# Own projection, retention and mLSTM attention of a bidirectional hybrid layer in one block, with weight pieces by heads

### What does this kernel compute?

```python
def group_norm(h, g):
    hf = h.astype(F32)
    mu = jnp.mean(hf, -1, keepdims=True)
    var = jnp.mean(jnp.square(hf - mu), -1, keepdims=True)
    y = (hf - mu) * lax.rsqrt(var + EPS)
    B, T, H, D = h.shape
    return y.reshape(B, T, H * D) * g.astype(F32)

...

def retention_scan(q, k, v, log_gamma, s0):
    idx = jnp.arange(CHUNK, dtype=F32)
    lg = log_gamma.astype(F32)[:, None]
    diff = idx[:, None] - idx[None, :]
    mask = diff >= 0
    intra = jnp.where(mask, jnp.exp(lg[:, :, None] * jnp.where(mask, diff, 0.0)), 0.0)
    inter = jnp.exp(lg * (idx + 1.0))
    to_end = jnp.exp(lg * (CHUNK - 1.0 - idx))
    chunk_decay = jnp.exp(lg[:, 0] * CHUNK)

    def step(s, xs):
        qi, ki, vi = xs
        sc = jnp.einsum('bhtd,bhsd->bhts', qi, ki) * intra
        o = jnp.einsum('bhts,bhse->bhte', sc, vi) + jnp.einsum('bhtd,bhde->bhte', qi, s) * inter[..., None]
        s_new = s * chunk_decay[:, None, None] + jnp.einsum('bhsd,bhse->bhde', ki * to_end[..., None], vi)
        return s_new, o

    s_fin, oc = lax.scan(step, s0.astype(F32), (to_chunks(q), to_chunks(k), to_chunks(v)))
    return from_chunks(oc), s_fin

def mlstm_scan(q, k, v, log_i, log_f, C0, n0, m0):
    causal = jnp.tril(jnp.ones((CHUNK, CHUNK), bool))

    def step(carry, xs):
        C, nv, m = carry
        qi, ki, vi, li, lf = xs
        b = jnp.cumsum(lf, -1)
        log_inter = b + m[..., None]
        log_intra = jnp.where(causal, b[..., :, None] - b[..., None, :] + li[..., None, :], -jnp.inf)
        m_t = jnp.maximum(log_inter, jnp.max(log_intra, -1))
        w_inter = jnp.exp(log_inter - m_t)
        w_intra = jnp.exp(log_intra - m_t[..., None])
        sc = jnp.einsum('bhtd,bhsd->bhts', qi, ki) * w_intra
        num = jnp.einsum('bhts,bhse->bhte', sc, vi) + jnp.einsum('bhtd,bhde->bhte', qi, C) * w_inter[..., None]
        den = jnp.sum(sc, -1) + jnp.einsum('bhtd,bhd->bht', qi, nv) * w_inter
        h = num / jnp.maximum(jnp.abs(den), jnp.exp(-m_t))[..., None]
        b_end = b[..., -1]
        log_w_end = b_end[..., None] - b + li
        m_new = jnp.maximum(b_end + m, jnp.max(log_w_end, -1))
        decay = jnp.exp(b_end + m - m_new)
        w_end = jnp.exp(log_w_end - m_new[..., None])
        C_new = C * decay[..., None, None] + jnp.einsum('bhs,bhsd,bhse->bhde', w_end, ki, vi)
        n_new = nv * decay[..., None] + jnp.einsum('bhs,bhsd->bhd', w_end, ki)
        return (C_new, n_new, m_new), h

    xs = (to_chunks(q), to_chunks(k), to_chunks(v), to_chunks(log_i), to_chunks(log_f))
    (C_f, n_f, m_f), hc = lax.scan(step, (C0.astype(F32), n0.astype(F32), m0.astype(F32)), xs)
    return from_chunks(hc), C_f, n_f, m_f

def mixer(h, init, latent, w_in, conv_w, ret_decay_logit, mlstm_gate_bias, ret_gn_g, mlstm_gn_g, w_out):
    B, T, _ = h.shape
    s_ret0, C0, n0, m0 = init
    proj = h @ w_in
    cuts = [W_RET, 2 * W_RET, 3 * W_RET, 4 * W_RET, 4 * W_RET + 2 * W_ML, 4 * W_RET + 3 * W_ML, 4 * W_RET + 4 * W_ML]
    rq, rk, rv, rg, mqk, mv, mo, mgate = jnp.split(proj, cuts, axis=-1)

    rq = rq.reshape(B, T, H_RET, HD_RET)
    rk = rk.reshape(B, T, H_RET, HD_RET) * (HD_RET ** -0.5)
    if latent:
        rq, rk = axial_rope(rq), axial_rope(rk)
    q = jnp.transpose(rq.astype(F32), (0, 2, 1, 3))
    k = jnp.transpose(rk.astype(F32), (0, 2, 1, 3))
    v = jnp.transpose(rv.reshape(B, T, H_RET, HD_RET).astype(F32), (0, 2, 1, 3))
    log_gamma = jax.nn.log_sigmoid(ret_decay_logit.astype(F32))
    o_f, s_f = retention_scan(q, k, v, log_gamma[0], s_ret0[:, 0])
    o_b, s_b = retention_scan(flip_t(q), flip_t(k), flip_t(v), log_gamma[1], s_ret0[:, 1])
    o_ret = o_f + flip_t(o_b)
    ret_y = group_norm(jnp.transpose(o_ret, (0, 2, 1, 3)), ret_gn_g) * jax.nn.silu(rg.astype(F32))

    mqk = jax.nn.silu(centred_conv(mqk, conv_w))
    mq, mk = jnp.split(mqk, 2, axis=-1)
    q = jnp.transpose(mq.reshape(B, T, H_ML, HD_ML).astype(F32), (0, 2, 1, 3))
    k = jnp.transpose(mk.reshape(B, T, H_ML, HD_ML).astype(F32), (0, 2, 1, 3)) * (HD_ML ** -0.5)
    v = jnp.transpose(mv.reshape(B, T, H_ML, HD_ML).astype(F32), (0, 2, 1, 3))
    gates = mgate.astype(F32).reshape(B, T, N_DIR, 2, H_ML) + mlstm_gate_bias.astype(F32)
    gates = jnp.transpose(gates, (2, 3, 0, 4, 1))
    log_i = gates[:, 0]
    log_f = jax.nn.log_sigmoid(gates[:, 1])
    h_f, C_f, n_f, m_f = mlstm_scan(q, k, v, log_i[0], log_f[0], C0[:, 0], n0[:, 0], m0[:, 0])
    h_b, C_b, n_b, m_b = mlstm_scan(flip_t(q), flip_t(k), flip_t(v), flip_t(log_i[1]), flip_t(log_f[1]),
                                    C0[:, 1], n0[:, 1], m0[:, 1])
    h_ml = h_f + flip_t(h_b)
    ml_y = group_norm(jnp.transpose(h_ml, (0, 2, 1, 3)), mlstm_gn_g) * jax.nn.sigmoid(mo.astype(F32))

    out = jnp.concatenate([ret_y, ml_y], -1).astype(h.dtype) @ w_out
    new_state = (jnp.stack([s_f, s_b], 1), jnp.stack([C_f, C_b], 1),
                 jnp.stack([n_f, n_b], 1), jnp.stack([m_f, m_b], 1))
    return out, new_state

def layer(x, cond, init, latent, w_ada, b_ada, norm1_g, norm2_g, w_in, conv_w, ret_decay_logit,
          mlstm_gate_bias, ret_gn_g, mlstm_gn_g, w_out, w_ff1, w_ff2):
    mod = (jax.nn.silu(cond) @ w_ada + b_ada)[:, None, :]
    sh1, sc1, g1, sh2, sc2, g2 = jnp.split(mod, 6, axis=-1)
    h = rms_norm(x, norm1_g) * (1 + sc1) + sh1
    a, st = mixer(h, init, latent, w_in, conv_w, ret_decay_logit, mlstm_gate_bias, ret_gn_g, mlstm_gn_g, w_out)
    x = x + g1 * a
    h = rms_norm(x, norm2_g) * (1 + sc2) + sh2
    f = jnp.square(jax.nn.relu(h @ w_ff1)) @ w_ff2
    x = x + g2 * f
    return x, st
```

### Which lines change?

`own_projection` and `attention` become one block, `own_mixer`. Its weights come in 32 pieces of 128 x 1024 elements: eight for the values, each a quarter of the contraction for all 512 columns, accumulated over four pieces in PSUM; then key and query of one retention head after the other; then key, query and output gate of one mLSTM head after the other; then the four retention gates. ScalarE rounds a piece and VectorE takes the remainder, two pieces ahead, in a ring of five. A head's scores, weights, outputs, norm and transposition stand at fixed places between the products of later pieces, and the sums of the mLSTM state between the products of the retention pieces. Outputs have tokens on partitions and features along the free dimension. The mLSTM values have a 129th column of ones, so the sum of the weights comes out of the same matmul as the numerator; the norm works with per-partition scalars, and the result is transposed back. Rows of the mLSTM gates are spread over the partitions by a DMA through DRAM, not by matmuls with `sel`. Sigmoids are written with tanh. VectorE, not GpSimd, multiplies the queries with their decays. One barrier, and the second block's loads of tables behind it, are gone.

```diff
@@ -136,6 +136,7 @@
         keep_sems = {name: whole.sem(f"{name}_stored") for name in OUTS}
         s = {"kml": nc.dram_tensor("mlstm_keys", [TILES, P, W], F32).ap(),
              "sret": nc.dram_tensor("retention_states", [P, 2, HEADS, HD], F32).ap(),
+             "rows": nc.dram_tensor("gate_rows", [HEADS, 2, 2, OWN], F32).ap(),
              "vml": nc.dram_tensor("mlstm_values", [TILES, P, HEADS * AUG], F32).ap()}
         keep = {
             "stored": keep_sems,
@@ -155,21 +156,9 @@
                 keep["wg_raw"] = wg_raw
             keep["wg"] = c2.enter_context(nc.sbuf_tensor("wg", [P, 2, KT * NG + P - NG], F32R))
             other_tokens(nc, a, s, keep, out)
-            with ExitStack() as c3:
-                def sb3(name, shape):
-                    return c3.enter_context(nc.sbuf_tensor(name, shape, F32))
-                for name in ("qr", "kr", "qm", "km", "gr", "gm"):
-                    keep[name] = sb3(name, [P, HEADS, OWN])
-                for name in ("vr", "vm"):
-                    keep[name] = sb3(name, [P, STILES, W])
-                keep["sml"] = sb3("sml", [P, 2, HEADS, AUG])
-                keep["row4"] = sb3("row4", [G, 4, OWN])
-                keep["ucol"] = sb3("ucol", [P, STILES, G])
-                own_projection(nc, a, s, keep, out)
-                keep["first_raw"] = ctx.enter_context(nc.sbuf_tensor("first_raw", [P, FIRST, KT, P], F32, side="right"))
-                keep["first_loaded"] = ctx.enter_context(nc.semaphore("first_loaded"))
-                attention(nc, a, s, keep)
+            keep["first_raw"] = ctx.enter_context(nc.sbuf_tensor("first_raw", [P, FIRST, KT, P], F32, side="right"))
+            keep["first_loaded"] = ctx.enter_context(nc.semaphore("first_loaded"))
+            own_mixer(nc, a, s, keep, out)
         output_mlp(nc, a, s, keep, out)
...
+def own_mixer(nc, a, s, keep, out):
+    PIECES = ([("rv", q) for q in range(4)] + [("mv", q) for q in range(4)]
+              + [(b, h) for h in range(HEADS) for b in ("rk", "rq")]
+              + [(b, h) for h in range(HEADS) for b in ("mk", "mq", "mo")] + [("rg", h) for h in range(HEADS)])
+    BLOCKS = ("rk", "rq", "mk", "mq", "mo", "rg")
+    TAKE, RET, ML = 2 * HEADS, 2 * HEADS, 4 * HEADS
+    RING, AHEAD, KV_RING, V_RING = 5, 2, 3, 2
     CHUNKS = 4
     CK = KT // CHUNKS
     BATCH = TILES // 2
+    STATES = TAKE + 1
+    TINY = 1e-38
...
+        w = m.sb("w", [P, RING, 2, D], F32R)
...
+        acc = m.ps("acc", [P, 3, 512])
         aux = m.ps("aux", [P, 512])
+        sc = m.ps("sc", [P, 2, 512])
+        num = m.ps("num", [P, 2, 512])
...
+        ret_out = acc[:, 2, 0:STILES * P].rearrange("p (c e) -> p c e", c=STILES)
+        ml_out = num[:, :, 0:STILES * AUG].rearrange("p d (c e) -> p d c e", c=STILES)
...
+            def load_piece(n):
+                kind, i = PIECES[n]
+                if n >= RING:
+                    sp.wait_ge(done, n - RING + 1)
+                if kind in ("rv", "mv"):
+                    src = a["w_in"][RV if kind == "rv" else MV, :, 2 * i:2 * i + 2, :].rearrange("p k n -> p (k n)")
+                else:
+                    src = a["w_heads"][BLOCKS.index(kind), i]
+                sp.dma_start(w_raw[:, n % RING, 1, :], src).then_inc(w_loaded[n % RING], 16)
...
+            def split_weights(n):
+                act.wait_ge(w_loaded[n % RING], 16 * (n // RING + 1))
+                act.activation(w[:, n % RING, 0, :], w_raw[:, n % RING, 1, :], ACT.Copy).then_inc(w_hi, 1)
...
+            def sum_state(g):
+                if g == 0:
                     pe.wait_ge(cols_read, 3)
+                    pe.wait_ge(val_read, 2 * STILES)
+                else:
+                    pe.wait_ge(state_step, 2 * g)
+                for v in tiles_of(g):
+                    i = min(v, TILES - 1)
+                    first, final = sum_ends(v)
+                    pe.wait_ge(kv_loaded[i % KV_RING], 32 * (i // KV_RING + 1))
+                    pe.wait_ge(vw_ready, v + 1)
+                    for h in range(HEADS):
+                        last = pe.matmul(num[:, h // 2, h % 2 * AUG:(h % 2 + 1) * AUG], keys[:, i % KV_RING, h * HD:(h + 1) * HD],
+                                         vw[:, v % V_RING, h, :], start=(first and h % 2 == 0), stop=final, skip_group_check=True)
+                    last.then_inc(kv_done, 1)
...
+            def retention(h):
+                pe.wait_ge(weighed, STILES * (h + 1))
+                pe.wait_ge(qd_ready, 2 * h + 2)
+                if h:
+                    pe.wait_ge(normed, h)
+                else:
+                    pe.wait_ge(sret_ready, 1)
+                    pe.wait_ge(cols_read, 3)
+                for c in range(STILES):
+                    dst = acc[0:rows_of(c), 2, c * P:(c + 1) * P]
+                    for i in range(STILES):
+                        n = rows_of(i)
+                        pe.matmul(dst, aret[0:n, h % 2, i, corner(c)], vr[0:n, i, h * HD:(h + 1) * HD], start=(i == 0), stop=False)
+                    for d in range(2):
+                        last = pe.matmul(dst, qdec[:, h % 2, d, corner(c)], sret[:, d, h, :], start=False, stop=(d == 1))
+                last.then_inc(out_done, 1)
+            def mlstm(h):
+                pe.wait_ge(weighed, STILES * (HEADS + h + 1))
+                pe.wait_ge(qw_ready, 2 * h + 2)
+                if h:
+                    pe.wait_ge(summed, HEADS + h)
+                else:
+                    pe.wait_ge(flagged, 1)
+                    pe.wait_ge(ones_ready, 1)
+                for d in range(2):
+                    for c in range(STILES):
+                        dst = ml_out[0:rows_of(c), d, c, :]
+                        pe.matmul(dst, qw[:, h % 2, d, corner(c)], smf[:, d, h, :], start=True, stop=False)
+                        tiles = range(c + 1) if d == 0 else range(c, STILES)
+                        for i in tiles:
+                            n = rows_of(i)
+                            last = pe.matmul(dst, wts[0:n, h % 2, d, i, corner(c)], vm[0:n, i, h, :], start=False, stop=(i == tiles[-1]))
+                last.then_inc(out_done, 1)
...
+            def flip(u):
+                pe.wait_ge(normed, u + 1)
+                if u < HEADS:
+                    bank = sc[:, 1, :]
+                    pe.wait_ge(weighed, STILES * (u + 1) + 2)
+                else:
+                    bank = acc[:, 2, :]
+                    if u > HEADS:
+                        pe.wait_ge(o_ready, u - HEADS)
+                for c in range(STILES):
+                    n = rows_of(c)
+                    last = pe.transpose(bank[:, corner(c)], hs[0:n, u % 2, c, :], keep["ident"][0:n, 0:n])
+                last.then_inc(flipped, 1)
...
+            for n, (kind, j) in enumerate(PIECES):
+                slot = n % RING
+                pe.wait_ge(w_lo, n + 1)
+                if kind in ("rv", "mv"):
+                    if n == 4:
+                        pe.wait_ge(zeroed, 3)
+                    for i in range(STILES):
+                        rows = rows_of(i)
+                        last = product(pe, value_bank(n, i)[0:rows, :], 2,
+                                       lambda c, e: hT[:, c, 2 * j + e, 1 + i * P:1 + i * P + rows],
+                                       lambda c, e: w[:, slot, c, e * W:(e + 1) * W], first=(j == 0), final=(j == 3))
+                else:
+                    if n - 2 >= TAKE:
+                        pe.wait_ge(*read_of(n - 2))
+                    else:
+                        pe.wait_ge(val_read, STILES)
+                    last = product(pe, acc[:, n % 2, 0:OH], KT, lambda c, e: w[:, slot, c, e * P:(e + 1) * P], lambda c, e: hT[:, c, e, 0:OH])
+                last.then_inc(done, 1)
+                if n == TAKE - 1:
+                    rows_to_columns()
+                if kind == "rq" or (kind in ("rk", "mk") and n > RET and n <= ML):
+                    exchange(n - 1)
                 for h in range(HEADS):
+                    if n == RET + 4 + 2 * h:
+                        score(h, 2)
+                if 0 <= n - STATES < SUMS:
+                    sum_state(n - STATES)
+                for h in range(HEADS):
+                    if n == RET + 3 + 2 * h:
+                        score(h, 0)
+                        score(h, 1)
+                    if n == RET + 4 + 2 * h:
+                        retention(h)
+                    if n == ML + 3 + 3 * h:
+                        for i in range(STILES):
+                            score(HEADS + h, i)
+                    if n == ML + 4 + 3 * h:
+                        mlstm(h)
+                    if n == RET + 6 + 2 * h:
+                        flip(h)
+                    if n == ML + 6 + 3 * h:
+                        flip(HEADS + h)
...
+            def split_weights(n):
+                dve.wait_ge(w_hi, n + 1)
+                dve.tensor_tensor(w[:, n % RING, 1, :], w_raw[:, n % RING, 1, :], w[:, n % RING, 0, :].bitcast(F32), ALU.subtract
```

(147 more changed lines are left out.)

1215 lines of the change are left out of this document (488 added, 727 removed).

### What does the profiler show before the change?

How to read it: one execution, slowest core, us unless ns; L and a number is a source line. 1 busy time by engine, 2 the same in 40 slices (tenths; PEclk the granted TensorE clock), 3 DMA queues, 4 the chain that set the end, 5 groups by cost and what they waited for, 6 DMA issues and landing times. The chain is left out here.

```text
span 1063.5 us, 13913 instructions; the slowest of 8 cores (1039.7 to 1063.5 us)
## 1 busy us (share of the span) xinstructions
PE 924.5 (87%) x5494; PEld 827.6 (78%) x5494; DVE 563.2 (53%) x1074; ACT 368.2 (35%) x588; POOL 96.9 (9%) x51
## 2 busy tenths in 40 slices
PE   1757899999999997758799695999979899999996
PEld 1547798989898987658798593477769899999995
DVE  4766555555565657644568543432245666774432
ACT  2462433324342422354423203421023465543330
POOL 1000000000000000016544500200000000000000
PEclk9977999999999998969898776775659899999998
DMA  8961414141414140266425713000017367555431
GB/s 258 311 200 58 125 41 125 41 125 41 125 41 125 42 131 31 73 192 185 145 87 151 166 61 130 1 1 1 0 44 241 101 221 255 158 175 158 149 112 45
DMA packets 72544, 124.21 MB, mean 117 GB/s; under 512 B 8096, under 2 KB 49824, under 8 KB 71840
## 3 DMA queue, kind: packets, MB, share of 16 engines
q1 hardware_dynamic: 67968, 115.27, 35.6%
q10 hardware_dynamic: 4512, 8.07, 2.7%
HBM read 113.03 MB, written 10.15 MB: 116 GB/s over the span
## 5 line engine op out<-in xcount | busy, mean ns | idle before, releaser
L123 PE MATMUL oth_acc<-oth_w,oth_hT 128*128 128x512 f32 x336 | 134.6, 401 | 0.0
L124 PE MATMUL oth_acc<-oth_w,oth_hT 128*128 128x512 f32 x336 | 134.4, 400 | 0.0
L125 PE MATMUL oth_acc<-oth_w,oth_hT 128*128 128x512 f32 x336 | 134.2, 400 | 0.0
L123 PE MATMUL mlp_acc<-mlp_yT,mlp_w 128*128 128x294 f32 x320 | 99.2, 310 | 7.0 <-DVE mlp_yT L2163 4.8
L125 PE MATMUL mlp_acc<-mlp_yT,mlp_w 128*128 128x294 f32 x320 | 97.4, 304 | 0.0
L124 PE MATMUL mlp_acc<-mlp_yT,mlp_w 128*128 128x294 f32 x320 | 97.3, 304 | 0.0
L123 PE MATMUL mlp_acc<-mlp_fT,mlp_w 128*128 128x294 f32 x256 | 77.0, 301 | 0.0
L1409 POOL TENSOR_TENSOR own_w<-own_raw,own_w 128x2048 fp32r<-128x2048 f32 x15 | 68.6, 4580 | 83.9 <-ACT own_w L1141 83.9
L124 PE MATMUL mlp_acc<-mlp_fT,mlp_w 128*128 128x294 f32 x256 | 76.3, 298 | 0.0
L125 PEld LDWEIGHTS oth_acc<-oth_w,oth_hT 128*128 128x128 f32 x336 | 64.4, 192 | 15.2
L125 PE MATMUL mlp_acc<-mlp_fT,mlp_w 128*128 128x294 f32 x256 | 76.1, 297 | 0.0
(11 more groups left out here) (300 smaller groups left out, 2116.7 us busy)
## 6 DMA issues: line engine op xcount, KB each, us to landing
own_raw<-in_w_in SPq DMA_DIRECT2D x16, 1024.0 KB, 7.2
first_raw<-in_w_ff SPq DMA_DIRECT2D x32, 512.0 KB, 3.8
mlp_raw<-in_w_ff SPq DMA_DIRECT2D x32, 512.0 KB, 3.7
oth_ada<-in_w_ada SPq DMA_DIRECT2D x96, 128.0 KB, 2.3
oth_stage<-in_w_ada SPq DMA_DIRECT2D x8, 1024.0 KB, 12.9
x<-in_x_other SPq DMA_DIRECT2D x6, 1040.0 KB, 8.5
oth_w_raw<-in_w_in SPq DMA_DIRECT2D x8, 512.0 KB, 13.4
oth_w_raw<-in_w_in SPq DMA_DIRECT2D x4, 1024.0 KB
```

What stands on the lines that cost most here:

```text
L123: pe.matmul(acc, left(1, k), right(0, k), start=(first and k == 0), stop=False)
L124: pe.matmul(acc, left(0, k), right(1, k), start=False, stop=False)
L125: last = pe.matmul(acc, left(0, k), right(0, k), start=False, stop=(final and k == n - 1))
```

### What were the times without the change?

| what | value |
|---|---|
| time, three runs | 1057.25, 1058.18, 1060.15 us; median 1058.18 us |
| the profiled execution | 1065.42 us |
| its span on the slowest core (core 2) | 1063.5 us |
| spans of the cores | 1039.7 to 1063.5 us |
| mean granted TensorE clock of core 2 | 0.888 |
| TensorE busy | 924.5 us, 87% |
| VectorE busy | 563.2 us, 53% |
| ScalarE busy | 368.2 us, 35% |
| GpSimd busy | 96.9 us, 9% |
| moved by DMA | 124.21 MB, mean 117 GB/s |

### What did the forecast say?

The prediction took TensorE to bound the block, with VectorE becoming its rival: 187 us at full clock, 225 us at 0.83, plus 33 us make 258 us for 338 us, 80 us less, thus 978 us, range 952 to 1008 us.

### Did it help?

The edit saved 8.0% of the run time.

The changed kernel takes 976.87 us (median of four runs) against 1059.16 us for the kernel before beside it: the ratio is 0.9203, with a 95% interval of 0.9156 to 0.925. The forecast was 978 us, and its range of 952 to 1008 us holds the time. The profiled execution took 974.63 us, with a span of 972.4 us on the slowest core.

A forecast was written before the change was run, and what follows sets the result against it.

The forecast's parts named there:

- Work: Matmuls and transpositions of the new block on TensorE: 187 us in sum at full clock.
- The products of the weights: Feature and value products on TensorE at full clock: 576 feature matmuls 79 us, 144 wider value matmuls about 33 us.
- the 132 output matmuls: Attention outputs of 128 or 129 columns, at the state sums' price of about 0.24 us each: 32 us.
- The clock: TensorE in the new block: granted clock of about 0.83, as mixed work had, making 187 us into 225 us.
- Waits: TensorE waits and ends in the new block: 33 us on top of 225 us.
- the loop of state sums: Retention pieces: state sum, addition, weighing, next state sum makes TensorE wait some 15 us; its 60 matmuls cost 15 us.
- the start and the chain of gate rows: Start of the block and the gate-row chain: 10 us.
- the end: The last head's chain and ends of the block: 8 us.
- VectorE's 8 us a retention piece: Eight retention pieces: VectorE becomes TensorE's rival, with an estimated 8 us of its work a piece.
- the mLSTM ones: mLSTM pieces: VectorE and TensorE both need 5 to 6 us a piece.
- The base: Block before, first product to first output product: 338 us, to become 258 us, 80 us less.
- The rival: 24 head pieces: serialised four-engine chains take 12 us each, not 7; block 360 us, time 1080 us; slower given 0.04.

### Why the time came out as forecast, and where the forecast was off

**The cause of the gain.** The time fell from 1059.16 to 976.87 us because attention no longer runs behind the products but between them, and with fewer matmuls. Before, attention of eight heads ran behind all products: on core 4 the 149.5 us that hold it had TensorE busy for 129 us at a mean granted clock of 0.68. Split into full-clock work, loss to a lower clock and idle time (means of cores 4 to 7), the block of projection and attention fell from 223.9 + 50.8 + 47.8 = 322.5 us to 195.1 + 16.1 + 28.1 = 239.3 us. The clock gave 35 us, the waits 20 us, the work 29 us. The first two are the larger part. Order was tested: with the attention of only four of the eight heads moved behind the last product, all instructions kept, the block grew by 38.8 us, 27.2 us of it idle time and 13.5 us clock. That shows what the order is worth in the changed kernel. It does not show that order alone took away the old loss, since the old attention lost 38 to 41 us to the clock on these cores and only 14 us to waits. That this loss was tied to its fp32 matmuls is shown in part, by fillers (under the clock, below).

Half of the 20 us of waits is the change of blocks. At the start of the old attention, core 4:

```profile
643.27 0.58 PE L1718 MATMUL att_den<-ident,row 64*128 64x64 f32 x3 [6.80 <-DVE att_en_col L1844]
647.09 1.31 PE L1628 MATMUL att_bank<-row,att_sel 64*128 64x294 f32 x2 [3.23 <-DMA att_sel<-in_sel]
```

TensorE waited there, behind the barrier, 6.8 us for VectorE's first result and 3.2 us (3.7 us on two cores) for a table that the new block does not load.

A second part goes back to VectorE, which by the trace was held up beside GpSimd. On each of cores 4 to 7 before, ten VectorE instructions of the projection took 32 to 33 us more in sum than others of their form, and each ended 0.2 to 0.6 us behind a GpSimd instruction that split weights. One such pair:

```profile
546.52 4.58 POOL L1409 TENSOR_TENSOR own_w<-own_raw,own_w 128x2048 fp32r<-128x2048 f32 x1 [3.59 <-ACT own_w L1141]
546.61 4.82 DVE L1320 TENSOR_TENSOR kr<-own_turn 128x294 f32<-128x294 f32 x1
```

The other three additions of this form took 0.47 us. In the changed kernel, where VectorE takes the remainders itself, no VectorE instruction of the block was stretched like this. TensorE waited 7.5 us on each of these cores for rope halves from VectorE before, 6.3 us of it in one wait that ended at 527.65 us on core 4, right behind two instructions stretched from 0.3 to 4.6 and 4.5 us; the changed block has no such wait on any of them. What this part is worth by itself was not measured.

The Trainium skill, in "Perfetto Trace Analysis", section "Optimization Strategy", says that a kernel whose most-contended engine changes over time may gain by interleaving its regimes. The windows of this case agree: on core 4, products with 0.42 of DMA and heads with 0.08 became pieces with 0.32 to 0.44.

**The clock.** Attention before shows low clocks with hardly an idle record: busy 129 of 149.5 us at 0.68. With 192 dense fp32r matmuls of 296 columns among its fp32 matmuls it ran at 0.83, and 28.2 us more work cost 8.3 us of the mean block, or 14 us of the spans beside the kernel before on the same chip. So the kind of work counts, beside the waits. In the changed kernel the fp32 work of the mLSTM heads ran at 1.00 between products; after a wait of 4.46 us in a retention head the outputs ran at 0.50 for 8.4 us. The Trainium skill, "TensorE: Matmul & The Clock Gate", section "What's actually happening", has it that "the default state is throttled, and activity releases the throttle". The wait and the 0.50 (1.2 GHz) behind it agree. Attention before is the other case: its records made the engine busy for 86% of the stretch and the clock was 0.68 all the same. There the measurement decides.

**Step by step.** The forecast was a sum of work at full clock, the clock, and waits, in place of a block of 338 us.

- *Work: 187 us at full clock forecast, 195.1 us measured.* The products of the weights were priced rightly: 79 us forecast for the features, about 81 us from the records (stretches at 0.50 brought to full clock by the factor of 1.81). (Their price of 0.137 us does not come out of the row it was given with, which makes 111.34 us at 0.83 over 727 records 0.127 us; but products did start every 0.136 us.) The term that was short is the 132 output matmuls, priced at 0.24 us like the state sums, 32 us. The 72 of the mLSTM heads took 21.7 us at full clock on core 4 (two records each), 0.30 us each, and at that price all 132 make 40 us, 8 us more (an estimate):

```profile
604.20:692.70 88.50, 21.68 (x144) 1.00 0.32 91
```

- *The clock: this step failed.* The forecast took 0.83 for mixed work, from the feature products of core 2, which makes 38 us of loss (225 - 187). Measured: 16.1 us of loss, 0.92 while busy. Core 2 was one of two cores that had 0.83 to 0.84 there; the other six had 0.91 to 0.94. One core's window had been read as a property of the work.
- *Waits: 33 us forecast, 28.1 us measured.* The sum was near and the largest place right: 15 us forecast for the loop of state sums, 15.8 us idle in the retention pieces. The other places were not: the start and the chain of gate rows, forecast at 10 us, had 2.3 us; the mLSTM and gate pieces, with no term for waits, 4.3 us; the end 5.6 us for 8 us. The loop of state sums was priced at 15 us of work and 15 us of waits; without it the block was 33.6 us shorter, 14.0 us of work, 12.8 us of idle time and 6.8 us of clock.
- *VectorE's 8 us a retention piece, forecast as the rival of TensorE: this was off.* Its busy time was 62.6 us in ten such pieces, 6.3 us a piece, yet a piece took 10.5 us on core 4. VectorE was not full; it and TensorE waited for each other in order. It waited 23.7 us for the last matmul of retention outputs, and TensorE 7.8 us for weighed scores, then ran slow. The mLSTM and gate pieces took 88.5 us for fourteen, 6.3 us a piece, near the 5 to 6 us forecast for the mLSTM ones.
- *The base: this step failed, and hid the clock's error.* The forecast, 80 us less than before, set 258 us against 338 us, the block of the slowest core of one profile. The typical block was 322.5 us before (cores 4 to 7) and 239.3 us after, and that profiled execution was 7 us slower than the median of its kernel. So the new block was 19 us shorter than forecast, and the old one 16 us shorter than assumed. The two cancel to 83 us where 80 us were forecast, and the time of 976.87 us lies 1 us from 978 us. The sum was right by two errors of opposite sign: the time came out by luck as near as it did.
- *The rival, that in-order chains between four engines serialise the head pieces to 12 us each:* it did not come, but the chains are real. Retention pieces took 10.5 us, and with products gone from between the mLSTM heads one head took 16.5 us. The rival's own sum was short: 24 pieces at 12 us in place of 7 us add 120 us to the 258 us, which makes 378 us and 1098 us, not the 360 us and 1080 us given.

The waits of the retention pieces after, core 4 (engine, line, what it waited for, sum, times, longest):

```profile
DVE mix_stat L1776 <- PE mix_acc L1460: 23.7, 3, 8.5
DVE mix_vw L1629 <- DMA mix_values<-mlstm_values: 9.4, 2, 6.5
...
PE mix_acc L1458 <- DVE mix_aret L1707: 7.8, 3, 4.5
...
PE mix_num L1419 <- DVE mix_vw L1629: 7.1, 2, 4.8
```

The 9.4 us for values read back from DRAM are two waits at the start of the loop; TensorE's 7.1 us behind them are the same event on the next engine, not a second cost.

**How much is which.** Matmuls of the kinds that the change removed (168 in fp32), run beside its own, cost 56.6 us: 45.6 us of work, 9.9 us of clock. The change also added outputs in pieces of 128 columns and transpositions, so the net is the 29 us of the split. Shares from undoing one part each (38.8 us for the order of half of the heads, 56.6 us for the work) add to more than the gain of 83 us, since each is measured in the presence of the other. The order of the retention heads, the barrier and the move of the remainders from GpSimd to VectorE were not undone by themselves.

### What carries over to other kernels?

When a stage of small fp32 matmuls with chains through other engines follows a stage of dense products, put the one between pieces of the other: the gain is waits and clock together, and moving four of eight heads back out cost 38.8 us. The chains must still be served in time: in the retention pieces VectorE came to the scores last, and TensorE waited 4.46 us and then ran at 0.50. Once it stands there, TensorE is the limit and every matmul left out counts in full (45.6 us of work put back cost 56.6 us), so sums as a 129th column and per-partition scalars are worth their trouble. When a forecast rests on one core's window, look at the same window on the other cores first, for the old block's length as well as for its clock.

### What did the runs show of the hardware?

- Matmul records that fill a stretch do not mean full clock: attention before was busy for 129.07 of 149.50 us at 0.68 on core 4. Adding 28.2 us of dense fp32r work raised it to 0.83 there and cost 8.3 us in the mean block (14 us in the mean span, beside the kernel before on the same chip).
- Added matmuls can be free: 168 fp32r matmuls, 24.5 us of work, in an attention stage with an open chain changed the block by -0.9 us; most of them filled idle time (20.0 us).
- An idle stretch of 4.46 us was followed by 8.4 us at 0.50 for fp32 outputs that had no further gap, 31 records.
- A product of 296 columns started 246 ns behind the one before at a clock of 0.50 and 136 ns at 1.00, a factor of 1.81 and not 2.
- VectorE instructions that met a GpSimd subtraction from SBUF to SBUF could end only with it: an addition of 0.47 us took 4.82 us and ended 0.3 us behind a GpSimd subtraction of 4.58 us that had started 0.09 us ahead. In the block before, ten such instructions took 32 to 33 us more than their usual length on each of cores 4 to 7; others, such as those that read PSUM (523 ns), ran beside the same GpSimd instructions at their usual length. A mean hides it: the four key additions average 1.56 us with a median of 0.47 us, the value weighings 871 ns (core 2) with a median of 690 ns, which is what they took after (687 ns).
- The changed kernel on two chips: equal work and idle time in its block (194.4 and 28.8 us against 195.1 and 28.1 us) and 5 us more lost to the clock. Its gain over the kernel before was a ratio of 0.9203 on the one chip and, by its profiled run alone, 0.927 on the other.
